# Head-selector matmuls of an SSD scan with 64 instead of 128 weight rows

## The chip, the cores and the metric

The kernel runs on one core of a Trainium2 chip. The metric is the device time of one execution in microseconds (us), lower is better.

## The reference

The reference is a small language model's forward pass over 256 tokens of width 1024: a first block (hybrid attention and RWKV, convolution feed-forward, sparse attention, convolution feed-forward) and a second block of two layers with modulated feed-forwards around a bidirectional Mamba-2 mixer (SSD) and a latent attention. The change is in the SSD mixer:

```python
A = -jnp.exp(a_log).reshape(2, g, r)
y_fwd = ssd_chunked(xs, dt[:, :, 0], A[0], Bm, Cm)
y_bwd = flip(ssd_chunked(flip(xs), flip(dt[:, :, 1]), A[1], flip(Bm), flip(Cm)))
y = y_fwd + y_bwd + xs * d_skip.reshape(g, r)[..., None]
```

For each of 32 heads and each direction, token j gives to token i the product C_i . B_j, times exp of the difference of a running sum of dt * A at i and j, times dt_j * x_j; tokens on the wrong side of the diagonal give nothing.

## The kernel before

The kernel is one program of ten stages. Each stage has a projection (matmuls of split weights), its mixer and an output projection. Engines are ordered by semaphores alone: each has its own instruction order, written out by hand, and a wait stands where another engine's result is needed. All 256 tokens of a head are one piece.

In the SSD stage, the function `ssd_run` first projects. Between the projection's column blocks, `beside(c)` places small work. At c == 17 to 21 it prepares the tiles that the scan's row terms need. `acum` holds the running sums. Four TensorE transposes (L2320) put them into 64 rows of a PSUM bank, one row for each head and part. ScalarE copies them to `acT[0:64, :]`. VectorE (DVE) turns rows 32 to 63 into what is left over (the tile's type, fp32r, is coarser than fp32, so a number is held as two parts), copies the identity to `idr`, clears rows 64 to 127 of `acT` and of `sel` (L2333, L2334), and makes the selector `sel` (L2335): column h of it has a one in row h and one in row 32 + h.

The scan is a loop of 18 steps over pairs of heads, below. Its functions:

- `rows(h)`, on TensorE, fills two PSUM banks `X[h % 2]` with, for each token pair, a mask (0 or minus 1e30) and the running sum of head h. It is four matmuls: the identity `idr` by 512 mask columns (L2441), column h of `sel`, broadcast to 128 columns, by the 512 columns of `acT` (L2442), and the same two for 256 more columns (L2443, L2444). It waits until `exponentials(h - 2)` has read the banks.
- `exponentials(h)`, on ScalarE (ACT), is four activations (L2461 to L2464) from these banks to one of four buffers `ee`. From head 4 on it waits for the `sums` that read this buffer last.
- `products(h)`, on DVE (L2474, L2476), multiplies by the C.B products.
- `sums(c)`, on TensorE (L2492), multiplies the buffers of heads 2c and 2c + 1 by their x; the weights have 64 columns, and the two heads write different halves of the output rows.
- `finish(c)` on DVE (L2501, L2503), `square(c)` on ScalarE (L2512) and `square_sums(c)` on TensorE (L2520) follow for the norm.

```python
for n in range(18):
    if n < 16:
        exponentials(2 * n)
        exponentials(2 * n + 1)
    if n < 15:
        rows(2 * n + 2)
    if 1 <= n <= 16:
        sums(n - 1)
    if n < 15:
        rows(2 * n + 3)
```

The step goes on with `products` of the pair, `finish(n - 1)`, `square(n - 2)` and `square_sums(n - 2)`; at n == 12 and 14 a chunk of the next weights is split (L569 on ScalarE, L575 on DVE). After the loop comes the norm (L2573) and the output projection (L727).

Of the kernel before, what the change touches and what calls it, by code (L numbers as in the profile page):

```python
# [14 lines left out]
P = 128  # L15
# [216 lines left out]
def build(nc, dram, out, pat, cat):  # L232
    V, A, E = nc.vector, nc.scalar, nc.tensor
    ctx = ExitStack()
    with ctx:
# [55 lines left out]
        def bank(b):  # L291
            return psum[:, b, :]

        def banks(b, n):
            return psum[:, b:b + n, :].rearrange("p b n -> p (b n)")
# [17 lines left out]
        def spread(ap, shape):  # L313
            return ap.to_broadcast(shape)
# [96 lines left out]
        def whole(ap):  # L411

            return ap.bitcast(F32)
# [1748 lines left out]
        def ssd_run(h_pts, project, nxt):  # L2162
# [14 lines left out]
            acT, idr, sel = (beyond.take(n, F32R) for n in (512, P, 32))  # L2177
# [67 lines left out]
            def beside(c):  # L2245

                if c == 4:
                    @block.scalar
                    def _(_e):
                        A.wait_ge(*at["abs"])  # L2250
                        A.activation(Arow, prm("a_log"), ACT.Exp)
                        at["exp"] = act.count(A.activation(bias, bias, ACT.Exp).then_inc(act.sem, 1))
# [74 lines left out]
                if c == 21:  # L2327
                    @block.vector
                    def _(_e):
                        V.wait_ge(*at["acT"])  # L2330
                        V.tensor_tensor(acT[32:64, :], bank(1)[32:64, :], whole(acT[32:64, :]), ALU.subtract)
                        V.tensor_copy(idr, ident)
                        V.memset(whole(acT[64:128, :]), 0.0)  # L2333
                        V.memset(whole(sel[64:128, :]), 0.0)  # L2334
                        at["rows"] = dve.count(V.tensor_tensor(sel[0:64, :], ident[0:64, 0:32], ident[0:64, 32:64],  # L2335
                                                               ALU.add).then_inc(dve.sem, 1))
                    at["t_free", 0] = at["t_free", 1] = at["rows"]
# [87 lines left out]
            X = [banks(2 * q, 2) for q in range(2)]  # L2425
# [3 lines left out]
            def rows(h):  # L2429
                q = h % 2  # L2430

                @block.tensor
                def _(_e):
                    if h >= 2:
                        E.wait_ge(*x_free[h - 2])
                    else:
                        E.wait_ge(*at["masks"])
                        E.wait_ge(*at["rows"])
                        E.wait_ge(*z_made)
                    one_head = spread(sel[:, h:h + 1], [P, P])  # L2440
                    E.matmul(X[q][:, 0:512], idr, masks[:, 0:512], start=True, stop=False)  # L2441
                    E.matmul(X[q][:, 0:512], one_head, acT, start=False, stop=True)  # L2442
                    E.matmul(X[q][:, 512:768], idr, masks[:, 384:640], start=True, stop=False)  # L2443
                    ins = E.matmul(X[q][:, 512:768], one_head, acT[:, 128:384], start=False, stop=True)  # L2444
                    at["X", h] = pe.count(ins.then_inc(pe.sem, 1))

            def exponentials(h):
# [433 lines left out]
```

## Time and profile before

| | us |
|---|---|
| median of 3 runs | 2169.36 (2169.22 to 2170.14) |
| time of the profiled execution | 2169.36 |
| its span, first to last instruction | 2167.2 |
| TensorE busy | 1971.2 (91%) |
| DVE busy | 1448.2 (67%) |
| ScalarE busy | 1178.7 (54%) |

PE is TensorE's matmul, PEld its weight load, ACT is ScalarE. A matmul is shown as "128*64 128x256": the weights have 128 rows and 64 columns, the moving operand has 128 rows and 256 columns. The profile names every type f32 on TensorE, fp32r too. Matmuls are pipelined, so their durations overlap; the distance from one start to the next is what one costs. Start times are microseconds from the span's start.

### The profile page before, as it was taken

The numbers are of one execution on the slowest core, as the hardware profiler recorded it, in microseconds if no ns is written. First come the engines' busy times: TensorE is split into PE (matmuls) and PEld (weight loads), VectorE is DVE, ScalarE is ACT, GpSimd is POOL, SyncE is SP. The second block draws the span as 40 slices with busy tenths as digits, with TensorE's granted clock in tenths as the row PEclk, the third lists the DMA queues.
The fourth block names the chain that finished last, engine by engine and source line by source line (L and its number), as shares of the span: only waits on it lengthen the run. The fifth ranks groups of instructions, "written<-read, shape, count | busy, mean of one in ns | idle before, by whom it ended". The sixth has DMA issues, their size and how long they took to land.

```text
span 2167.2 us, 36831 instructions
## 1 busy us (share of the span) xinstructions
PE 1971.2 (91%) x14962; PEld 1791.1 (83%) x14962; DVE 1448.2 (67%) x2244; ACT 1178.7 (54%) x2110; POOL 0.2 (0%) x4
## 2 busy tenths in 40 slices
PE   6896999898778999899989989999989988589998
PEld 6885999798556999799989967799989976368998
DVE  5666877631756777777777766877787761566554
ACT  5534655551545665756566676655565651464432
POOL 0000000000000000000000000000000000000000
PEclk9998999996888999999999999999999998689999
DMA  7303666342104766588733411688778841304551
GB/s 298 108 4 136 224 241 216 137 165 98 50 1 164 259 228 224 194 302 293 251 117 146 156 60 39 235 311 278 255 258 295 281 156 44 116 30 175 175 190 64
DMA packets 96537, 377.89 MB, mean 174 GB/s; under 512 B 5745, under 2 KB 5873, under 8 KB 95601
## 3 DMA queue, kind: packets, MB, share of 16 engines
q1 hardware_dynamic: 96368, 375.54, 48.6%
q8 instruction: 119, 1.95, 0.4%
q14 instruction: 50, 0.40, 0.1%
HBM read 374.47 MB, written 1.05 MB: 173 GB/s over the span
## 4 chain that ended last, share of the span: by engine, by line
PE 81%; DVE 12%; ACT 4%; issue 2%; DMA 0%; DVEq 0%; SPq 0%; ACTq 0%
PE psum L920 33%; PE psum L936 16%; PE psum L662 9%; PE psum L727 5%; PE psum L656 2%; PE psum L1170 2%; PE psum L903 2%; DVE buf L575 2%; PE psum L2720 1%; PE psum L504 1%; PE psum L2088 1%; PE psum L1538 1%; DVE htok L2379 1%; PE psum L1071 1%; PE psum L2492 1%
## 5 line engine op out<-in xcount | busy, mean ns | idle before, releaser
L920 PEld LDWEIGHTS psum<-buf,buf 128*128 128x128 f32 x6048 | 741.9, 192 | 9.4
L920 PE MATMUL psum<-buf,buf 128*128 128x256 f32 x6048 | 745.7, 283 | 0.0
L936 PE MATMUL psum<-buf,buf 128*128 128x512 f32 x1584 | 383.5, 391 | 2.2 <-DVE buf L985 2.2
L936 PEld LDWEIGHTS psum<-buf,buf 128*128 128x128 f32 x1584 | 289.2, 188 | 57.8 <-DVE buf L985 3.0
L818 DVE TENSOR_TENSOR buf<-ring,buf 128x1024 fp32r<-128x1024 f32 x264 | 311.2, 1220 | 9.7 <-DVE modT L874 7.5
L662 PE MATMUL psum<-buf,buf 128*128 128x256 f32 x2064 | 258.9, 286 | 6.2 <-DVE buf L575 5.7
L812 ACT ACTIVATE buf<-ring 128x1024 fp32r<-128x1024 f32 x264 | 263.0, 1045 | 0.0
L662 PEld LDWEIGHTS psum<-buf,buf 128*128 128x128 f32 x2064 | 251.8, 193 | 11.0 <-DVE buf L575 10.0
L575 DVE TENSOR_TENSOR buf<-ring,buf 128x1024 fp32r<-128x1024 f32 x132 | 161.0, 1224 | 115.7 <-ACT buf L569 108.8
L834 DVE TENSOR_TENSOR buf<-ring,buf 128x1024 fp32r<-128x1024 f32 x132 | 161.7, 1225 | 86.3 <-ACT buf L829 86.3
L829 ACT ACTIVATE buf<-ring 128x1024 fp32r<-128x1024 f32 x132 | 139.6, 1058 | 87.7 <-PE psum L936 85.1
L847 DVE TENSOR_TENSOR buf<-buf,crow 128x1024 f32<-128x1024 f32 x144 | 171.9, 1219 | 0.0
L569 ACT ACTIVATE buf<-ring 128x1024 fp32r<-128x1024 f32 x132 | 138.4, 1052 | 42.3 <-PE psum L727 33.1
L954 ACT ACTIVATE htok<-psum 128x256 f32<-128x256 f32 x88 | 34.0, 386 | 229.0 <-PE psum L920 229.0
L858 ACT ACTIVATE buf<-buf 128x1024 f32<-128x1024 f32 x144 | 150.9, 1052 | 0.0
L981 DVE TENSOR_TENSOR htok<-htok,psum 128x256 f32<-128x256 f32 x132 | 55.4, 419 | 135.1 <-ACT htok L954 129.3
L727 PE MATMUL psum<-buf,buf 128*128 128x512 f32 x480 | 115.3, 403 | 11.4 <-DVE buf L575 11.4
L727 PEld LDWEIGHTS psum<-buf,buf 128*128 128x128 f32 x480 | 93.8, 196 | 32.1 <-DVE buf L575 12.2
L504 PE MATMUL psum<-early,htok 128*128 128x128 f32 x160 | 41.7, 429 | 69.8 <-DVE htok L493 69.1
L504 PEld LDWEIGHTS psum<-early,htok 128*128 128x128 f32 x160 | 27.7, 204 | 84.0 <-DVE htok L493 76.7
L966 DVE SCALAR_TENSOR_TENSOR htok<-htok,params 128x256 f32<-128x256 f32 x88 | 42.7, 485 | 57.8 <-ACT htok L960 56.2
L2379 DVE SCALAR_TENSOR_TENSOR htok<-htok,params 128x256 f32<-128x256 f32 x128 | 61.9, 484 | 8.8 <-ACT htok L2371 5.3
(352 smaller groups left out, 2037.2 us busy)
## 6 DMA issues: line engine op xcount, KB each, us to landing
ring<-in_w_ffn SPq DMA_DIRECT2D x88, 1536.0 KB, 7.3
buf<-in_w_mod SPq DMA_DIRECT2D x144, 512.0 KB, 4.9
ring<-in_w_conv SPq DMA_DIRECT2D x44, 1536.0 KB, 6.6
ring<-in_w_ssd_in SPq DMA_DIRECT2D x16, 1536.0 KB, 6.3
ring<-in_w_ns_in SPq DMA_DIRECT2D x9, 1536.0 KB, 7.3
ring<-in_w_hy_in SPq DMA_DIRECT2D x7, 1536.0 KB, 19.0
ring<-in_w_ssd_out SPq DMA_DIRECT2D x5, 1536.0 KB, 6.4
ring<-in_w_cmp SPq DMA_DIRECT2D x4, 1024.0 KB, 4.7
```

The costliest lines, as they stand in the source:

```text
L569: Ring.p = act.count(A.activation(parts[:, 0, :], raw, ACT.Copy).then_inc(act.sem, 1))
L575: Ring.p = dve.count(V.tensor_tensor(parts[:, 1, :], raw, whole(parts[:, 0, :]), ALU.subtract).then_inc(dve.sem, 1))
L662: ins = E.matmul(b[:, 0:T], w[:, wa, k, :], h[:, ha, k, :], start=k + n_ == 0, stop=k == KC - 1 and n_ == 2)
L727: ins = E.matmul(acc[:, t, h * 512:(h + 1) * 512], parts[:, la, k % 4, t * P:(t + 1) * P], wp[k % 3][:, wa, h * 512:(h + 1) * 512], start= ...
L812: Ring.p = act.count(A.activation(wu[j % 2][:, 0, part], raw, ACT.Copy).then_inc(act.sem, 1))
L818: up_split[j, g] = dve.count(V.tensor_tensor(wu[j % 2][:, 1, part], raw, whole(wu[j % 2][:, 0, part]), ALU.subtract).then_inc(dve.sem, 1))
L829: Ring.p = act.count(A.activation(wd[j % 2][:, 0, :], raw, ACT.Copy).then_inc(act.sem, 1))
L834: down_split[j] = dve.count(V.tensor_tensor(wd[j % 2][:, 1, :], raw, whole(wd[j % 2][:, 0, :]), ALU.subtract).then_inc(dve.sem, 1))
L847: mod_prod[c] = dve.count(V.tensor_tensor(w, w, crow[:, :], ALU.mult).then_inc(dve.sem, 1))
L858: Ring.mod_last = act.count(A.activation(w, w, ACT.Copy, accum_out=modT[:, c:c + 1]).then_inc(act.sem, 1))
L920: ins = E.matmul(b[:, g * T:(g + 1) * T], w[:, wa, g, k, :], h[:, ha, k, :], start=k + n_ == 0, stop=k == KC - 1 and n_ == 2)
L936: ins = E.matmul(acc[:, t, g * 512:(g + 1) * 512], hr[z][:, ha, t * P:(t + 1) * P], wd[z][:, wa, g * 512:(g + 1) * 512], start=j == 0 and ...
```

## The change

The two matmuls that add the running sums take only rows 0 to 63 of the selector and of `acT`, and the memsets of rows 64 to 127, which nothing reads any more, are gone. The masks matmuls keep 128 rows.

```diff
                         V.tensor_tensor(acT[32:64, :], bank(1)[32:64, :], whole(acT[32:64, :]), ALU.subtract)
                         V.tensor_copy(idr, ident)
-                        V.memset(whole(acT[64:128, :]), 0.0)
-                        V.memset(whole(sel[64:128, :]), 0.0)
...
-                    one_head = spread(sel[:, h:h + 1], [P, P])
+                    one_head = spread(sel[0:64, h:h + 1], [64, P])
                     E.matmul(X[q][:, 0:512], idr, masks[:, 0:512], start=True, stop=False)
-                    E.matmul(X[q][:, 0:512], one_head, acT, start=False, stop=True)
+                    E.matmul(X[q][:, 0:512], one_head, acT[0:64, :], start=False, stop=True)
                     E.matmul(X[q][:, 512:768], idr, masks[:, 384:640], start=True, stop=False)
-                    ins = E.matmul(X[q][:, 512:768], one_head, acT[:, 128:384], start=False, stop=True)
+                    ins = E.matmul(X[q][:, 512:768], one_head, acT[0:64, 128:384], start=False, stop=True)
```

## Rows read from the trace of the kernel before

**Rows 1.** The page: busy shares and the chain that ended last.

```profile
PE 1971.2 (91%) x14962; PEld 1791.1 (83%) x14962; DVE 1448.2 (67%) x2244; ACT 1178.7 (54%) x2110; POOL 0.2 (0%) x4
PE 81%; DVE 12%; ACT 4%; issue 2%; DMA 0%; DVEq 0%; SPq 0%; ACTq 0%
```

**Rows 2.** Timeline of TensorE, one period: start us, us, what, count, [idle before].

```profile
1286.21 0.50 PE L2441 MATMUL psum<-buf,buf 128*128 128x512 f32 x1 [0.29 <-ACT buf L2464]
1286.55 0.39 PE L2442 MATMUL psum<-buf,buf 128*128 128x512 f32 x1
1286.78 0.28 PE L2443 MATMUL psum<-buf,buf 128*128 128x256 f32 x1
1286.89 0.28 PE L2444 MATMUL psum<-buf,buf 128*128 128x256 f32 x1
1287.10 0.87 PE L2492 MATMUL psum<-buf,hT 128*64 128x256 f32 x8
1288.55 0.19 PEld L2441 LDWEIGHTS psum<-buf,buf 128*128 128x128 f32 x1 [0.39 <-issue]
1289.23 0.53 PEld L2520 LDWEIGHTS psum<-small,buf 128*128 128x128 f32 x4
1290.14 0.50 PE L2441 MATMUL psum<-buf,buf 128*128 128x512 f32 x1 [0.29 <-ACT buf L2464]
```

**Rows 3.** Chain that ended last, same period: start us, us, engine and line.

```profile
1287.17 1.48 PE psum L2492 x16
...
1288.73 0.13 ACT buf L2461
...
1289.71 0.39 ACT buf L2464
...
1290.14 0.50 PE psum L2441
```

**Rows 4.** Busy time in the scan: PE, PEld, DVE, ACT, POOL, clock, DMA.

```profile
1264.00:1320.00 56.00, 51.34 (x389) 37.97 (x389) 43.51 (x87) 43.35 (x132) 0.00 (x0) 1.00 0.01 1
```

**Rows 5.** Timeline of TensorE in the first stage, 128 to 64 rows and back.

```profile
30.76 1.48 PE L662 MATMUL psum<-buf,buf 128*128 128x256 f32 x11
...
31.96 0.28 PE L662 MATMUL psum<-buf,buf 128*128 128x256 f32 x1
32.16 0.18 PEld L1265 LDWEIGHTS psum<-buf,params 64*128 64x128 f32 x1
32.17 0.48 PE L1265 MATMUL psum<-buf,params 64*128 64x256 f32 x1
32.17 0.48 PE L1266 MATMUL psum<-buf,params 64*128 64x256 f32 x1
32.49 0.38 PE L1265 MATMUL psum<-buf,params 64*128 64x256 f32 x1
32.70 0.38 PE L1265 MATMUL psum<-buf,params 64*128 64x256 f32 x1
33.79 0.38 PE L1266 MATMUL psum<-buf,params 64*128 64x256 f32 x1
34.09 0.39 PE L662 MATMUL psum<-buf,buf 128*128 128x256 f32 x1
```

**Rows 6.** Timeline of the weight loads in an attention stage.

```profile
560.46 0.19 PEld L1170 LDWEIGHTS psum<-buf,buf 15*64 15x64 f32 x2 [0.17 <-issue]
560.82 0.41 PEld L1170 LDWEIGHTS psum<-buf,buf 128*64 128x64 f32 x4 [0.17 <-issue]
```

**Rows 7.** Timeline of TensorE in the last attention, 128 to 96 rows.

```profile
1905.46 0.27 PE L1143 MATMUL psum<-early,buf 128*128 128x128 f32 x1
1905.46 0.30 PEld L1071 LDWEIGHTS psum<-buf,buf 96*128 96x128 f32 x2
```

**Rows 8.** Line L2441 from 1264 us: ns min/median/max, first and last start.

```profile
L2441 PE MATMUL psum<-buf,buf x30: 494/499/505, 1264.1 to 1320.0; 128*128 128x512 f32 x30
```

**Rows 9.** Timeline at the scan's start, ScalarE and TensorE.

```profile
1260.88 1.28 ACT L428 ACT_TABLE_LOAD   x1
1264.06 0.50 PE L2441 MATMUL psum<-buf,buf 128*128 128x512 f32 x1 [1.42 <-ACT buf L2464]
1264.74 0.28 PE L2444 MATMUL psum<-buf,buf 128*128 128x256 f32 x1
1265.09 0.53 ACT L2461 ACTIVATE buf<-psum,small 128x256 f32<-128x256 f32 x1
```

**Rows 10.** Timeline of DVE around the memsets, and the loads behind them.

```profile
1175.86 0.48 DVE L2333 MEMSET buf<- 64x512 f32 x1
1176.30 0.09 DVE L2334 MEMSET buf<- 64x32 f32 x1
1176.40 0.18 DVE L2335 TENSOR_TENSOR buf<-early 64x32 fp32r<-64x32 f32 x1
1181.25 0.30 PEld L662 LDWEIGHTS psum<-buf,buf 128*128 128x128 f32 x2 [0.26 <-DVE buf L575]
```

**Rows 11.** Busy time of L2573 behind the scan: PE, PEld, clock, DMA.

```profile
1330.00:1334.00 4.00, 4.00 (x21) 4.00 (x21) 0.50 0.00 0
1334.60:1335.40 0.80, 0.80 (x9) 0.80 (x8) 0.96 0.00 0
1326.00:1340.00 14.00, 6.37 (x32) 6.18 (x32) 0.76 0.20 68
```

## Prediction

> **What bounds the kernel now.** I read the page's busy shares first: TensorE is busy 91% of the span and carries 81% of the chain that ended last [rows 1], so time added to TensorE is likely to be seen. The changed matmuls (L2442, L2444) lie in the scan of the SSD stage. The timeline of TensorE there [rows 2] shows one period of the loop, two heads long. L2441, the first matmul of `rows`, starts at 1286.21 (even head), 1288.55 (odd head) and 1290.14 (even head again): a period of 3.93 us. The reader is to see what is back to back. `rows` of the even head takes 1286.21 to 1287.10, 0.89 us; `sums` (L2492) runs to 1288.55, 1.45 us; `rows` of the odd head and the square sums (L2520) follow, and the last of their four weight loads (1289.23, 0.53 long, each load 0.19) starts near 1289.57, so the next load could start near 1289.68, 1.13 us after 1288.55. TensorE then stands until 1290.14, about 0.45 us, for ScalarE's last exponential, L2464. The chain of waits [rows 3] says how the loop closes: L2492 releases L2461, its four exponentials release the next even L2441. `rows` of the even head is thus on the chain, and that of the odd head has 0.45 us of cover. The granted clock is full in this stretch, and PE is busy 51.34 of 56.00 us [rows 4].
>
> **The change part by part.** The two masks matmuls keep 128 rows of weights; the two head matmuls get 64. Their columns, loads and count stay (64 matmuls in all). Do 64 rows stream faster? A 64-row load takes 0.18 to 0.19 us as a 128-row one does [rows 2, 5]. Where 64-row matmuls win elsewhere, two lie on different halves of the array at once (L1265 and L1266 start together [rows 5]); here both lie in the lower half, one after the other. I book nothing for that.
>
> What the change adds is alternation: 128, 64, 128, 64 rows within each `rows(h)`. In the trace every unblocked change between 128 and 64 or fewer rows leaves a hole. From L662 (128*128) at 31.96 to the first load of L1265 (64*128) is 0.20 us, though L662's 256 columns take 0.12 from one to the next (eleven in 1.48 us, the last 0.28 long) [rows 5]. From 128*64 to 15*64 and back, the loads stood 0.17 us, marked "issue", with neither output nor first partition changed [rows 6]. Of 64*128 to 128*128 the nearest row is L1266 at 33.79 to L662 at 34.09, 0.30 us for 256 columns of a slower type that come every 0.21 [rows 5]. In the loop, L2444 at 1286.89 to L2492's load at 1287.10 is the same thing with columns: 0.21 in place of 0.12 [rows 2]. So the new load starts about 0.10 us after the old stream. Then the load isn't hidden any more: L2441 to L2442 is 0.34 where the load is exposed, L2442 to L2443, also 512 columns, 0.23 [rows 2]: 0.11 more. Against a matmul that follows without a switch a switch costs 0.19 to 0.20 us; I take 0.195. The Trainium skill ("TensorEngine Tiling (Array Packing)", Key Properties) says that changing the tiling mode drains TensorE. By that rule the change pays at every switch; it gives the sum no other term, and the trace agrees, with the 0.17 us holes. A counterexample bounds it from below: 128*128 to 96*128 has no hole, the load starts with the matmul ahead of it at 1905.46 [rows 7].
>
> Even head: three new switches, +0.585 us (the fourth, to L2492's 64 columns, is there already). Odd head: three, and a fourth from L2444 to L2520, whose load is hidden today: +0.78 us. TensorE's own period becomes 0.89 + 0.585 + 1.45 + 1.13 + 0.78 = 4.84 us. The chain through ScalarE becomes 3.93 + 0.585 = 4.51 us. The longer rules: TensorE, +0.91 us a period; the 0.45 us of cover are used up. What is late next: the odd head's exponentials start about 0.1 us later, and products and `sums` of that pair have more room than that.
>
> How many periods: From head 2 on, L2441 starts 30 times, from 1264.1 to 1320.0 [rows 8]. Square sums lie in the periods from the start of head 6 to that of head 30, which are twelve: 12 x 0.91 = 10.9 us. Ahead of them: `rows(0)` and `rows(1)` lie under the table load (0.88 to 1262.17) and the first exponentials, cost near 0; head 2's sum is ready at 1265.02 (L2444, 1264.74 + 0.28) and is taken at 1265.09, so +0.585 makes ScalarE 0.5 us late [rows 9]; the period from head 4 to 6 has no square sums, the chain through ScalarE rules, +0.585. Behind them: head 30's own +0.585; then DVE work (a split of 1.22 us and the products) ends the scan as now. Sum: 0.5 + 0.6 + 10.9 + 0.6 = 12.6 us.
>
> The two memsets removed take 0.54 us together on DVE (1175.86 to 1176.40) [rows 10]. They are in the chain, but in the next 6 us DVE holds TensorE up only by the stall at 1181.25, where the loads stood 0.26 us for L575 [rows 10]. Bounds: nothing to -0.54; I take -0.2. The acT and sel copies stay. No DMA is moved: its share in the scan is 0.01 [rows 4], and the next stage's loads move with the whole.
>
> Sum: +12.4 us. The profiled execution had a span of 2167.2 us and a time of 2169.36, which is also the median of the three runs; so 2181.8 us, +0.57%.
>
> **The rivals.**
> Odd heads stay covered (+9 us, 2178). TensorE's period stays under 4.51 us if the loads and streams of its four parts overlap by 0.33 us more than I add up, say the load of L2520 or of the next L2441. Then the chain through ScalarE rules everywhere: 15 x 0.585 = 8.8 less 0.2. For it: my 4.84 is a sum of four parts with no slack between them. Against: in [rows 2] the parts follow one another to 0.01 us.
> The load is pulled ahead (+4.5 us, 2173.9). The load of the other row count goes in while the old matmul streams, and only the 0.10 us stay. TensorE's period is 3.47 + 7 x 0.10 = 4.17, the chain 3.93 + 0.30 = 4.23: +0.30 for 15 periods. The Trainium skill ("TensorE: Matmul & The Clock Gate", Part 3, The mechanism) lets a load pass a running matmul where their row groups don't conflict. Against it in the trace: the masks matmul uses all rows, so they conflict, and in [rows 5, 6] the load starts only behind the hole.
> No switch (same, 2169.2). The array stays in its full shape, with rows left idle, as for the 96-row weights [rows 7]. All that remains is the memsets: 0 to -0.54. This is the rival on the other side; it decides if no load waits between L2441 and L2442. Against: [rows 5, 6] are for 64 and 15 rows. For: both are of the slower type with 0.21 us for 256 columns [rows 5], and no 64-row matmul of the changed type (fp32r) is in the trace.
> The clock drops (2210 or more). TensorE streams in a smaller share of the scan. At half clock L2573 ran 21 matmuls in 4.00 us, 0.19 each, against 9 in 0.80 us, 0.09 each, at nearly full clock [rows 11]. If 4.84 grew by only half of itself, 15 periods cost 36 us more. Against: none of the new holes is longer than the 0.39 us that the loads stand already [rows 2].
>
> **How the numbers follow.** A measurement of this kernel can tell about 0.2%, 4.3 us, from no change. Forecast (both halves pay, TensorE rules): 0.68. Odd heads covered: 0.12. Load pulled ahead: 0.04. No switch: 0.12. Clock: 0.03. A gain beyond 4.3 us: 0.01; the memsets can't give it. Slower 0.86, same 0.13, faster 0.01 (the pulled-ahead case split over the line, mostly slower). The likeliest case's own range: a switch of 0.17 to 0.22 us gives +10.5 to +14.5, and the half-clock stretch behind the scan (0.76 granted over 14 us [rows 11], so 6.7 us of half clock, worth 3.3 us if it went or doubled) may shift by its edges: 2178 to 2186. Taking in the covered rival and part of the way to the pulled-ahead one: 2175 to 2186.
>
> **What would show it.** In the profile after: L2442 and L2444 with 64*128 weights; "issue" holes near 0.2 us ahead of the loads of L2442, L2443, L2444 and L2520; L2441 to L2442 about 0.53 us; a period of 4.84 us; hardly any wait of L2441 for L2464 with square sums about; the span of L2441's starts 11 to 12 us longer; everything behind L2573 as before. No hole at 64 rows, or a period of 4.5, would make it wrong.

## The result: 1.7% slower, three times what was forecast

| | us |
|---|---|
| before, median of 4 runs | 2169.75 (2169.22 to 2171.04) |
| changed kernel, median of 4 runs | 2206.23 (2205.86 to 2209.34) |
| ratio | 1.017, 95% interval 1.0157 to 1.0182 |
| forecast | 2181.8 (2175 to 2186) |
| profiled execution of the changed kernel: time, span | 2199.52, 2197.7 |

The sign was right, the size was not: +36.5 us against +12.4. The profiled execution is 7 us faster than the median. The time that the changed kernel spends at a low clock, which is told below, differs from one execution to the next: the mean clock over the whole span is between 0.931 and 0.936 in its fifteen executions (0.934 in the profiled one). The line numbers after the memsets are two lower: L2439 to L2442 are `rows`, L2490 is `sums`, L2518 the square sums, L2571 the norm.

The page after, with the rows that answer to [rows 1]:

```profile
PE 2008.6 (91%) x14962; PEld 1802.8 (82%) x14962; DVE 1447.2 (66%) x2242; ACT 1179.8 (54%) x2110; POOL 0.2 (0%) x4
PE 84%; DVE 11%; ACT 3%; issue 2%; DMA 0%; DVEq 0%; SPq 0%; ACTq 0%
```

TensorE has 37 us more busy time, the other engines about 1 us. The timeline of TensorE after, one period in the middle of the scan, answers to [rows 2]:

```profile
1286.81 0.49 PE L2439 MATMUL psum<-buf,buf 128*128 128x512 f32 x1
...
1288.28 0.61 PE L2518 MATMUL psum<-small,buf 128*128 128x1 f32 x4
1288.74 0.48 PE L2439 MATMUL psum<-buf,buf 128*128 128x512 f32 x1
1289.15 0.18 PEld L2440 LDWEIGHTS psum<-buf,buf 64*128 64x128 f32 x1 [0.25 <-issue]
1289.58 0.19 PEld L2441 LDWEIGHTS psum<-buf,buf 128*128 128x128 f32 x1 [0.24 <-issue]
1289.89 0.18 PEld L2442 LDWEIGHTS psum<-buf,buf 64*128 64x128 f32 x1
1290.20 0.63 PEld L2490 LDWEIGHTS psum<-buf,hT 128*64 128x64 f32 x8
1291.65 0.51 PE L2439 MATMUL psum<-buf,buf 128*128 128x512 f32 x1
```

From one odd L2439 (1286.81) to the next (1291.65) is 4.84 us, to the hundredth what was forecast. Each load of the other row count (L2440, L2441, L2442) starts only when the matmul ahead of it is nearly over, and in this stretch L2439 no longer waits for ScalarE. One sign came out otherwise: from L2439 to L2440 it is 0.41 us (1288.74 to 1289.15) and not 0.53. The rest of that switch's price stands behind L2442 (0.31 us to L2490, where L2444 to L2492 took 0.21), so the sum is the same. But this is a stretch at full clock. The windows of the changed kernel (columns as in [rows 4]) show the rest:

```profile
1258.00:1262.00 4.00, 2.90 (x16) 1.70 (x14) 0.62 (x4) 3.09 (x6) 0.00 (x0) 1.00 0.82 323
1264.00:1282.00 18.00, 18.00 (x53) 8.96 (x52) 6.65 (x14) 7.15 (x23) 0.00 (x0) 0.50 0.00 1
1282.70:1299.50 16.80, 16.80 (x94) 9.89 (x93) 9.91 (x21) 10.71 (x34) 0.00 (x0) 1.00 0.00 1
1299.70:1303.10 3.40, 3.40 (x18) 2.04 (x18) 0.99 (x3) 0.17 (x2) 0.00 (x0) 0.50 0.00 0
1303.10:1306.50 3.40, 3.40 (x14) 1.88 (x15) 2.33 (x5) 2.90 (x9) 0.00 (x0) 1.00 0.00 0
1306.50:1310.00 3.50, 3.50 (x18) 1.96 (x16) 1.33 (x4) 0.85 (x3) 0.00 (x0) 0.51 0.00 0
```

The granted clock falls to half (1.2 GHz of 2.4) two microseconds into the scan, comes back, and falls again. PE is shown as busy 100% in both states, so the busy share doesn't tell them apart. At half clock a period is longer. The timeline from 1268:

```profile
1268.53 0.79 PE L2439 MATMUL psum<-buf,buf 128*128 128x512 f32 x1
1269.25 0.79 PE L2440 MATMUL psum<-buf,buf 64*128 64x512 f32 x1
1269.97 0.58 PE L2441 MATMUL psum<-buf,buf 128*128 128x256 f32 x1
1270.48 0.58 PE L2442 MATMUL psum<-buf,buf 64*128 64x256 f32 x1
1270.99 1.55 PE L2490 MATMUL psum<-buf,hT 128*64 128x256 f32 x8
...
1276.22 0.80 PE L2439 MATMUL psum<-buf,buf 128*128 128x512 f32 x1
```

7.69 us from 1268.53 to 1276.22, without square sums, where before a period took 3.93 with them. The whole scan, from the first L2441 (after: L2439) to the norm, before and then after:

```profile
1261.00:1329.30 68.30, 58.97 (x448) 43.74 (x448) 49.77 (x101) 51.59 (x151) 0.00 (x0) 0.99 0.02 7
```

```profile
1260.10:1360.30 100.20, 97.57 (x449) 55.10 (x449) 49.77 (x101) 53.38 (x151) 0.00 (x0) 0.78 0.01 5
```

The scan is 31.9 us longer. The switches explain 12.6 us of this by the forecast's sum, which holds at full clock. A mean clock of 0.78 is 0.22 x 2 x 100.2 = 44 us at half clock, and what these add is the other 19 us. Behind the scan nothing changed: 837.9 us from the norm to the end before (2167.2 - 1329.3), 837.4 after (2197.7 - 1360.3). The scan starts 0.9 us earlier than before, which is within what profiles of like kernels differ by (see e8).

### The profile page after: what moved, and what is told of

The parts are those of the page before. It is cut to its first block, busy times and chain, and to the rows that moved or that the text cites. A ratio compares the mean times of both kernels' runs of the same rounds, so it can differ in the third digit from the quotient of the medians.

```text
span 2197.7 us, 36829 instructions
## 1 busy us (share of the span) xinstructions
PE 2008.6 (91%) x14962; PEld 1802.8 (82%) x14962; DVE 1447.2 (66%) x2242; ACT 1179.8 (54%) x2110; POOL 0.2 (0%) x4
## 4 chain that ended last, share of the span: by engine, by line
PE 84%; DVE 11%; ACT 3%; issue 2%; DMA 0%; DVEq 0%; SPq 0%; ACTq 0%
PE psum L920 33%; PE psum L936 16%; PE psum L662 9%; PE psum L727 5%; PE psum L656 2%; PE psum L1170 2%; PE psum L903 2%; PE psum L2718 1%; PE psum L2490 1%; PE psum L504 1%; DVE buf L575 1%; PE psum L2088 1%; PE psum L1538 1%; PE psum L1143 1%; DVE buf L1089 1%
## 5 line engine op out<-in xcount | busy, mean ns | idle before, releaser
L727 PEld LDWEIGHTS psum<-buf,buf 128*128 128x128 f32 x480 | 93.1, 195 | 32.0 <-DVE buf L575 12.4
```

The source lines that it names most:

```text
L727: ins = E.matmul(acc[:, t, h * 512:(h + 1) * 512], parts[:, la, k % 4, t * P:(t + 1) * P], wp[k % 3][:, wa, h * 512:(h + 1) * 512], start= ...
```

## The experiments

What is it that lowers the clock: the holes at the switches (theory A), or that half of the array's rows stand idle (theory B)? Theory C, which came after the first four runs, is that both do. All times are medians but those of the scan; "scan" and "low", the time at half clock within the scan, come from one profile each, "low" from the scan's mean clock as above. They scatter: the changed kernel has 44 us, and e8, which differs from it by two memsets alone, 57.

| kernel | rows in `rows(h)` | switches within | scan us | low us | median us | ratio, 95% interval |
|---|---|---|---|---|---|---|
| before | all 128 | none | 68.3 | 1 | - | 1 |
| changed | 128, 64, 128, 64 | 3 | 100.2 | 44 | 2206.2 | 1.0157 to 1.0182 |
| e1 | 128, 128, 64, 64 | 1 | 74.4 | 10 | 2177.4 | 1.0020 to 1.0045 |
| e2 | 128, 96, 128, 96 | none | 69.9 | 3 | 2173.1 | 1.0005 to 1.0023 |
| e3 | all 128 | 4, by tiny matmuls | 97.5 | 31 | 2200.9 | 1.0126 to 1.0157 |
| e4 | all 64 | none | 109.9 | 103 | 2212.0 | 1.0176 to 1.0207 |
| e5 | as changed for odd heads | 3 or none | 81.6 | 21 | 2182.9 | 1.0032 to 1.0062 |
| e6 | all 128, `sums` first | none | 60.9 | 1 | 2163.4 | 0.9953 to 0.9979 |
| e7 | as changed, `sums` first | 3 | 106.5 | 60 | 2209.1 | 1.0138 to 1.0193 |
| e8 | as changed, memsets kept | 3 | 106.3 | 57 | 2207.8 | 1.0159 to 1.0196 |
| e9 | all 96 | none | 71.1 | 11 | 2173.5 | 1.0004 to 1.0022 |
| e10 | all 128, e4's numbers | none | 68.4 | 0 | 2171.5 | 0.9992 to 1.0010 |
| e11 | as e1, `sums` first | 1 | 72.9 | 7 | 2174.5 | 1.0005 to 1.0025 |
| e12 | all 128 | 2, by a tiny matmul | 77.4 | 11 | 2180.0 | 1.0028 to 1.0058 |

The kernel before, beside them, had 2170.1 (e1 to e4), 2171.1 (e5 to e8) and 2170.8 us (e9 to e12).

**e1, the masks first.**

```diff
 E.matmul(X[q][:, 0:512], idr, masks[:, 0:512], start=True, stop=False)
+E.matmul(X[q][:, 512:768], idr, masks[:, 384:640], start=True, stop=False)
 E.matmul(X[q][:, 0:512], one_head, acT[0:64, :], start=False, stop=True)
-E.matmul(X[q][:, 512:768], idr, masks[:, 384:640], start=True, stop=False)
```

> The changed kernel with the four matmuls of rows(h) in another order: both masks matmuls (128 rows), then both selector matmuls (64 rows). One switch of row count within rows in place of three. At full clock the price would be 0.195 us for an even head and 0.39 for an odd one, a period of 4.12 us through ScalarE (TensorE's own 4.06), so 15 x 0.2 less 0.9 for the memsets: about 2171 us. Theory A (the holes at the switches are what lowers the clock): most of the holes are gone, the granted clock stays 1.00 in the scan, 2169 to 2174 us. Theory B (64-row matmuls are what lowers the clock, holes or not): as many columns stream through 64 rows as in the changed kernel, the clock falls again, 2188 to 2206 us.

2177.4 us. The period was 4.13 us (4.12 expected), and the clock low for 10 us, at the start of the scan only. The 4.12 was the chain through ScalarE; the profile shows L2439 not waiting for ScalarE at full clock, so 4.13 is TensorE's own period, expected at 4.06. The time lies between the two theories: most of the loss went with the holes, yet some low clock stayed.

**e2, 96 rows.**

```diff
-one_head = spread(sel[:, h:h + 1], [P, P])
+one_head = spread(sel[0:96, h:h + 1], [96, P])
```

> The kernel before with 96 rows in the selector matmuls in place of 128, and rows 64 to 95 cleared as before. The trace shows no hole between 128 and 96 rows. Theory A: nothing changes, period 3.93 us, clock 1.00 in the scan, within 0.2% of 2169.4 us. Theory B: if fewer rows alone lower the clock, a part of the loss may show, a clock under 0.95 in the scan and over 2175 us; if only 64 rows do, nothing.

2173.1 us, 0.14% over before. No holes, a period of 3.93 us, and 3 us of low clock in its profile. So not every smaller row count makes a switch: 64 does, 96 doesn't. Whether the 3 us come from the 96 rows isn't shown: the mean clock of its ten executions is 0.943 or 0.944, not lower than before's, and of the 5.5 us by which its profiled span is longer (2172.7 against 2167.2) only 1.6 lie in the scan.

**e3, holes at full rows.**

```diff
 E.matmul(X[q][:, 0:512], idr, masks[:, 0:512], start=True, stop=False)
+E.matmul(bank(4)[0:HD, 0:1], ident[:, 0:HD], one_col, start=True, stop=True)
 E.matmul(X[q][:, 0:512], one_head, acT, start=False, stop=True)
```

and the same between the other two.

> The kernel before, all four matmuls of rows(h) with 128 rows, with a one-column fp32 matmul with 128 rows and 64 columns of weights (into an unused PSUM bank) between the first and second and between the third and fourth. Each makes two switches, with their holes, at full rows. Each should cost about 0.4 us: two a head, TensorE's period 3.47 + 1.6 = 5.1 us at full clock, about +14 to +17 us for the whole, 2185 us. Theory A: the clock falls in the scan as in the changed kernel (0.6 to 0.85), 2200 us or more. Theory B: the clock stays 1.00 and the time is 2183 to 2188 us.

2200.9 us. At full clock the period was 5.08 us. The clock fell for 31 us in all, with every matmul at 128 rows. Theory B alone is wrong: holes, with the tiny matmuls in them, suffice. They are not all of it either. At full clock e3 has a longer period (5.08 us) than the changed kernel, e7 and e8 with their 64-row matmuls (4.84 to 4.95), and yet less time at half clock (31 us against 44, 60 and 57).

**e4, all 64 rows.**

```diff
-E.matmul(X[q][:, 0:512], idr, masks[:, 0:512], start=True, stop=False)
+E.matmul(X[q][:, 0:512], idr[0:64, :], masks[0:64, 0:512], start=True, stop=False)
...
-A.activation(two_of(0), x4[:, 0:4:2, :], ACT.Exp, bias=by(0, 0))
+A.activation(two_of(0), x4[:, 0:4:2, :], ACT.Exp, bias=eps_col)
```

> The changed kernel with the masks matmuls at 64 rows too (identity and masks rows 0 to 63 only), so that all four matmuls of rows(h) have 64 rows and no switch lies within. Left out: the masks of 64 tokens, and the exponentials' bias is a constant, which keeps the numbers finite. Against the kernel before there is one switch more per pair on each side of the square sums. Theory A: period 3.93 us, clock 1.00, 2167 to 2171 us. Theory B: the clock falls in the scan, 2185 us or more.

2212.0 us, the slowest median of all, without one hole inside `rows`. The windows of e4: two microseconds into the scan the clock falls and doesn't come back until the scan is nearly over.

```profile
1262.60:1264.60 2.00, 1.64 (x8) 1.26 (x8) 0.00 (x0) 1.71 (x3) 0.00 (x0) 1.00 0.50 195
1264.60:1367.00 102.40, 101.14 (x415) 71.34 (x415) 47.91 (x95) 49.05 (x144) 0.00 (x0) 0.50 0.00 1
```

Theory A alone is wrong too. The holes that are left, at two more switches a pair around the square sums than before, don't explain it: e12 below adds four a pair at full rows and has 11 us of low clock. Both together made theory C: fewer rows and more holes each lower the clock. The idea is that the clock follows how much of the array is at work, by rows and by time; that the two are one quantity was not tested.

**e5, odd heads only.**

```diff
-one_head = spread(sel[:, h:h + 1], [P, P])
+k = 64 if h % 2 else P
+one_head = spread(sel[0:k, h:h + 1], [k, P])
```

> The kernel before (memsets kept), with the selector matmuls at 64 rows for odd heads only, whose rows lie off the chain with 0.45 us of cover. New switches: four per pair in place of seven. At full clock TensorE's period is 3.47 + 0.78 = 4.25 us, so 12 x 0.32 = +4 us, 2174 us. The first four runs say that both holes and 64-row matmuls lower the clock (theory C: it follows how much of the array is at work, by rows and by time). Theory C: half the dose of both, so the clock stays 1.00 but for 3 to 10 us at the start of the scan, 2174 to 2181 us. Theory A alone (holes): 2174 us, clock full.

2182.9 us, just above the range of theory C. The period was 4.27 us at full clock (4.25 worked out), the clock low once for 21 us, then full for 54 us. One of its four executions took 2176.4 us with a mean clock of 0.944, where the other three have 0.938: so, going by the mean clock, the same kernel can run with nearly none of this fall.

**e6, `sums` first, on the kernel before.**

```diff
-                if n < 15:
-                    rows(2 * n + 2)
                 if 1 <= n <= 16:
                     sums(n - 1)
+                if n < 15:
+                    rows(2 * n + 2)
```

> The kernel before with sums(n - 1) placed ahead of rows(2n + 2) instead of behind it; nothing else differs. The matmuls of sums then use the time in which TensorE waits for ScalarE. TensorE's own work of 3.47 us a pair becomes the bound: period 3.5 to 3.6 us in place of 3.93, about -5 us: 2163 to 2166 us, clock 1.00. If instead sums now waits for the products of its pair, the period stays 3.9 or grows, and nothing is gained.

2163.4 us, 0.34% faster than before, the one kernel that beats both. Its timeline shows a period of 3.40 us: both `rows` now follow one another with no switch between them, and `sums` fills the wait.

```profile
1289.22 0.50 PE L2441 MATMUL psum<-buf,buf 128*128 128x512 f32 x1
...
1290.03 0.40 PE L2441 MATMUL psum<-buf,buf 128*128 128x512 f32 x1
...
1290.73 0.50 PE L2520 MATMUL psum<-small,buf 128*128 128x1 f32 x4
1291.17 0.87 PE L2492 MATMUL psum<-buf,hT 128*64 128x256 f32 x8
...
1292.62 0.50 PE L2441 MATMUL psum<-buf,buf 128*128 128x512 f32 x1
```

**e7, `sums` first on the changed kernel** (diff as e6).

> The changed kernel with sums ahead of rows(2n + 2). TensorE is the bound in the changed kernel already (4.85 us at full clock), so the order gains at most 0.1 us a pair at full clock, and the clock falls as much as in the changed kernel: 2200 to 2208 us. If the waits had been what lowers the clock, it would stay higher here and the time near 2180 us.

2209.1 us, just above the range: the order takes nothing off. TensorE has no wait left that `sums` could fill, and even at full clock the period is 4.95 us, 0.1 longer than the changed kernel's, where a gain of up to 0.1 was expected. The clock was low for 60 us.

**e8, the memsets kept** (the two removed lines put back into the changed kernel).

> The changed kernel with the two memsets left in. By the sum of the prediction they are worth 0 to 0.54 us, so the time equals that of the changed kernel, 2206 us, within its scatter. Start of the scan: in the changed kernel's trace 1260.1 us, in that of before 1261.0; if the 0.9 us were the memsets', the scan would start near 1261 here in every profile, but single profiles of the other kernels gave 1260.5 to 1263.4.

2207.8 us, the same as the changed kernel within its scatter. The start of the scan was 1261.6; over all fourteen profiles it lay between 1260.1 and 1263.4 with no order by the memsets.

**e9, 96 rows in all four** (diff as e4 with 96 for 64, memsets of rows 64 to 95 kept).

> Like e4, with 96 rows in all four matmuls of rows(h) in place of 64. Left out: the masks of 32 tokens, and the exponentials' bias is a constant. No switch within rows, a period of 3.93 us at full clock. Theory C (the clock follows how much of the array is at work, by rows and by time): between e2 (no loss but for 3 us of low clock) and e4 (+42 us): some low clock, 2172 to 2195 us. If only a 64-row matmul counts less: 2169 to 2172 us.

2173.5 us, with 11 us of low clock at the start. All ten executions have a mean clock of 0.939 or 0.940, those of before 0.941 to 0.944, so this low clock comes back in each. Half of the way from 128 to 64 rows costs little (11 us of low clock against 103); the effect isn't in proportion.

**e10, e4's numbers at 128 rows.**

```diff
-V.tensor_copy(idr, ident)
+V.tensor_copy(idr[0:64, :], ident[0:64, :])
+V.memset(whole(idr[64:128, :]), 0.0)
```

with e4's constant bias.

> The control of e4: it computes what e4 does (rows 64 to 127 of the identity are zero, constant bias), with all matmuls of rows(h) at 128 rows, as in the kernel before. Theory C by declared rows: clock full, period 3.93 us, 2168 to 2173 us. If it was e4's numbers (zeros, no masks, other exponentials) that lowered the clock, the clock falls here too, 2200 us or more.

2171.5 us, no difference from before. The window over its scan:

```profile
1263.00:1331.40 68.40, 59.17 (x449) 43.70 (x449) 49.79 (x101) 51.47 (x151) 0.00 (x0) 1.00 0.02 7
```

e4 and e10 compute the same numbers. What differs is the declared row count, the two switches a pair around the square sums that come with it, and some memsets; with them go 41.5 us of scan. Two switches a pair are too few to do it (e12 has four more than before and 11 us of low clock), and the memsets lie 85 us ahead of the scan.

**e11, e1 and e6 together.**

> The order of e1 (both masks matmuls, then both 64-row selector matmuls) together with sums ahead of rows(2n + 2). TensorE's own period is 3.4 (as measured in e6) + 0.4 to 0.6 us. At full clock 2165 to 2172 us. Theory C: denser streaming than in e1 lifts the array's work, the 64 rows lower it against e6; low clock for 3 to 12 us as in e1, so 2168 to 2175 us, above e6.

2174.5 us, still above before and 11 us above e6; the intervals of e1 and e11 overlap. The period at full clock was 4.16 us (3.8 to 4.0 expected), so four new switches a pair cost 0.76 us on e6's 3.40, which makes most of the 11 us; the clock was low for 7 us. Even the best 64-row form tried loses to 128 rows.

**e12, one tiny matmul a head** (e3 without the second).

> Half the dose of e3: one one-column matmul of the other shape a head, between the first and second matmul of rows(h), all of these at 128 rows. e3 had a period of 5.08 us at full clock, 1.15 more than before for four tiny matmuls; TensorE's own is 3.4 to 3.5 without, so here 4.2 to 4.3: +4 to +5 us at full clock, 2175 us. Theory C: the clock is low for less time than e3's 31 us, 0 to 15 us, and the time is 2174 to 2183 us.

2180.0 us; 4.33 us a period at full clock (4.2 to 4.3 expected), low clock for 11 us against e3's 31.

## Why the prediction was wrong

- **A switch costs 0.195 us: right.** 4.84 us a period at full clock, as forecast: seven switches on 3.47. The other counts of switches give 0.20 (four in e5, 4.27), 0.19 (four in e11, on e6's 3.40) and 0.22 (three in e1, 4.13).
- **Even heads on the chain, odd heads past their cover: right.** L2439 doesn't wait for ScalarE's exponentials in the changed kernel, TensorE rules. "Odd heads stay covered" and "the load is pulled ahead" did not come about: the loads wait, [0.25 <-issue]. "No switch" fell with the same rows; e2 shows that it holds for 96 rows. The Trainium skill ("TensorEngine Tiling (Array Packing)", Key Properties) states that changing the tiling mode drains TensorE; the trace agrees, with the 0.24 and 0.25 us for which the loads stand at a change from 128 to 64 rows or back.
- **The memsets, -0.2 us: not seen.** No run tells them from nothing.
- **Clock stays full, with 0.97: wrong. This is the step that failed.** The sum has no term for the clock in the scan; it was left to a rival with 3 in 100. Measured, the clock was at half for 44 of 100.2 us, worth 19 us in the profiled execution, beside the switches' 12.6. That the rival has +36 us and the whole loss is +36.5 is chance: its 36 was a rough half of 4.84 a period in all 15 periods and came on top of +12.4, so it said 2210 or more, and 2206.2 lies below that, as the clock was low for less than half of the scan. The argument against was that none of the new holes is longer than the 0.39 us of before. That is true (0.38 us at most in the stretch shown), and the clock fell all the same. The change brings two things that lower the clock, each shown by itself: more holes (e3 and e12, at full rows) and 64 declared rows in place of 128 (e4 against e10). The prediction had asked whether 64 rows stream faster, found that they don't, and booked nothing, and so never asked what 64 idle rows do to the clock. How the 19 us divide between the two isn't shown.

The Trainium skill ("TensorE: Matmul & The Clock Gate", Part 1) has the clock set by how busy TensorE has been recently. The profile's PE share doesn't measure what counts there: e4 shows 101.14 of 102.40 us busy, at half clock throughout.

What stays open: why the low stretches differ in place from run to run, and why six variants (e1, e2, e5, e9, e11, e12) fall once, near the scan's start, and then stay at full clock. The first fall comes at much the same place: 1.75 to 2.0 us behind the scan's first matmul in nine of the eleven profiles that have one, 5.25 us behind it in e2 and e5. Ahead of that matmul TensorE stands for ScalarE (L2352, 1.10 us in the changed kernel), and the first periods have no `sums`. But the kernel before and e10 have the same start and no fall; that it plays a part was not tried. Nor was it tried whether a fall, once there, keeps itself up, as TensorE gets less done in a microsecond at half clock.

## What to carry to other kernels

A matmul with 64 rows of weights next to ones with 128 saves nothing and pays about 0.2 us at every switch; keep rows of zeros. Grouping the matmuls by row count takes most of the loss away, not all (e1: 0.33% over before). Where a loop leaves TensorE some waiting, ask of every edit that thins its work, in time or in rows, whether the clock will hold, and give that case a real chance: here it was 19 of the 31.9 us that the scan grew by. To speed such a loop, put ready matmuls into the wait, as e6 did.

## What the runs showed of the hardware

- Matmuls with 64 declared rows lower TensorE's granted clock where the same numbers with 128 rows, half of them zeros, don't (e4: 0.53 mean over the scan, 109.9 us; e10: 1.00, 68.4 us). Holes at switches lower it at full rows too (e3: 31 us at half clock, e12: 11).
- 96 rows beside 128 make no switch (period 3.93 us in e2), 64 rows do (0.19 to 0.22 us each in the changed kernel, e1, e5 and e11).
- PE can be shown as busy 100% at either clock (after, 1264 to 1282 at 0.50 and 1282.7 to 1299.5 at 1.00); the holes show in the loads' idle time and in the distance from start to start.
